# A two-layer diffusion backbone on eight cores: the last weight tiles of each projection are taken block by block, with block 0's postnorm between them

### What is the reference?

```python
for i in range(2):                       # for xp and, with its own modulation, for xs
    h = rmsnorm(x, g[0]) * (1 + sc_m) + sh_m
    m = fourier_mix(h) @ w_out if i == 0 else attention(h) @ w_out
    x = x + gt_m * rmsnorm(m, g[1])      # postnorm of the mixer
    f = rmsnorm(x, g[2]) * (1 + sc_f) + sh_f
    d = (silu(f @ w_gate) * (f @ w_up)) @ w_down
    x = x + gt_f * rmsnorm(d, g[3])      # postnorm of the FFN
```

### What does the change do?

The last two weight tiles of a two-block projection are both loaded; all their block-0 groups are done, then block 0's postnorm is emitted, then the block-1 groups of those two tiles. Block 1's postnorm is deferred as before. This holds for both kinds of projection; with one block the order is as it was. In the down projection `bg_step`, which emits queued side work, is no longer called for the last two tiles.

```diff
+        def finish_blocks_cb(msb, sq, gtg, nblk):
+            def after_blk(blk, first):
+                if first and nblk == 2:
+                    postnorm_apply(blk, msb, sq, gtg)
+                else:
+                    set_tails([blk], msb, sq, gtg)
+            return after_blk
+
-        def proj_w8(wdram, idxs, rhs_fn, blks, evac_fn):
-            for jp, widx in enumerate(idxs):
+        def proj_w8(wdram, idxs, rhs_fn, blks, evac_fn, after_blk, skew=2):
...
+            if len(blks) == 2 and skew:
+                for jp in range(n - skew):
+                    do(jp, load(jp), blks)
+                held = {}
+                for jp in range(n - skew, n):
+                    held[jp] = load(jp)
+                    do(jp, held[jp], [blks[0]])
+                after_blk(blks[0], True)
+                for jp in range(n - skew, n):
+                    do(jp, held[jp], [blks[1]])
+                after_blk(blks[1], False)
...
         def ffn(l, cd, blks):
...
+            if len(blks) == 2:
+                for dc in range(6):
+                    down(dc, dload(dc), blks)
+                    bg_step()
+                held = {dc: dload(dc) for dc in (6, 7)}
+                for dc in (6, 7):
+                    down(dc, held[dc], [blks[0]])
+                after_blk(blks[0], True)
+                for dc in (6, 7):
+                    down(dc, held[dc], [blks[1]])
+                after_blk(blks[1], False)
...
-            set_tails(blks, msb, sq, gtg)
```

More of the change, by code:

```diff
@@ L512, in postnorm_apply, with load, do @@
                 stt(xT[c, cs], tmp, gtg[c:c + 1], xT[c, cs], ALU.mult, ALU.add)
-        def proj_w8(wdram, idxs, rhs_fn, blks, evac_fn):
-            for jp, widx in enumerate(idxs):
+        def finish_blocks_cb(msb, sq, gtg, nblk):
[6 more added lines that the diff above has]
+        def proj_w8(wdram, idxs, rhs_fn, blks, evac_fn, after_blk, skew=2):
+            idxs = list(idxs)
+            blks = list(blks)
+            n = len(idxs)
+            def load(jp):
                 slot = w8.next()
-                dma_in("pool", slot, wdram[widx].rearrange("p (a b c) -> p a b c", a=2, b=8))
+                dma_in("pool", slot, wdram[idxs[jp]].rearrange("p (a b c) -> p a b c", a=2, b=8))
+                return slot
+            def do(jp, slot, bl):
                 for a in range(2):
                     oc = 2 * jp + a
-                    for blk in blks:
+                    for blk in bl:
                         bank = nb()
@@ L524, in proj_w8 @@
                         evac_fn(bank, oc, blk)
+            if len(blks) == 2 and skew:
[9 more added lines that the diff above has]
+                after_blk(blks[1], False)
+            else:
+                for jp in range(n):
+                    do(jp, load(jp), blks)
+                for i, blk in enumerate(blks):
+                    after_blk(blk, False)
         def ffn(l, cd, blks):
@@ L568, in ffn, with dload, down @@
             gtg = dvv(l, cd, 3)
-            for dc in range(8):
+            after_blk = finish_blocks_cb(msb, sq, gtg, len(blks))
+            def dload(dc):
                 slot = wd.next()
                 dma_in("pool", slot, dW[l * 8 + dc].rearrange("p (a b) -> p a b", a=NFC))
-                for blk in blks:
+                return slot
+            def down(dc, slot, bl):
+                for blk in bl:
                     bank = nb()
@@ L576, in ffn @@
                     postnorm_evac(bank, dc, blk, gtg, msb, sq)
-                bg_step()
-            set_tails(blks, msb, sq, gtg)
+            if len(blks) == 2:
[9 more added lines that the diff above has]
+                after_blk(blks[1], False)
+            else:
+                for dc in range(8):
+                    down(dc, dload(dc), blks)
+                    bg_step()
+                after_blk(blks[0], False)
             A.release(m0)
@@ L661, in fourier @@
             proj_w8(fwW, range(4), lambda ic, blk: fT[ic, blk * 512:(blk + 1) * 512], range(2),
-                    lambda bank, oc, blk: postnorm_evac(bank, oc, blk, gtg, msb, sq))
-            set_tails(range(2), msb, sq, gtg)
+                    lambda bank, oc, blk: postnorm_evac(bank, oc, blk, gtg, msb, sq),
+                    finish_blocks_cb(msb, sq, gtg, 2))
             A.release(m0)
@@ L840, in attention @@
             proj_w8(owW, range(4), lambda ic, blk: OT[ic, blk * 512:(blk + 1) * 512], qblks,
-                    lambda bank, oc, blk: postnorm_evac(bank, oc, blk, gtg, msb, sq))
-            set_tails(qblks, msb, sq, gtg)
+                    lambda bank, oc, blk: postnorm_evac(bank, oc, blk, gtg, msb, sq),
+                    finish_blocks_cb(msb, sq, gtg, len(qblks)))
             A.release(m0)
```

### Where does the old version spend its time?

How to read it: one execution, slowest core, us unless ns; L and a number is a source line. 1 busy time by engine, 2 the same in 40 slices (tenths; PEclk the granted TensorE clock), 3 DMA queues, 4 the chain that set the end, 5 groups by cost and what they waited for, 6 DMA issues and landing times.

```text
span 1870.1 us, 28588 instructions; the slowest of 8 cores (1851.2 to 1870.1 us)
## 1 busy us (share of the span) xinstructions
PE 1522.9 (81%) x8312; PEld 718.1 (38%) x8312; DVE 583.7 (31%) x1244; ACT 654.7 (35%) x1147; POOL 123.0 (7%) x238
## 2 busy tenths in 40 slices
PE   0299877999968868868896869999678797699994
PEld 0055322444423634433343324444235443244441
DVE  0211325221033156742207351210333572512104
ACT  2400154111244257757413551112442365411121
POOL 1011000110000011101110000001000000000000
PEclk9999987999978966678897969999789758799997
DMA  7699121784462599766884205434327402144332
GB/s 167 190 217 183 31 45 24 135 135 82 78 101 40 85 152 164 129 132 129 146 142 159 46 1 96 74 70 77 57 36 177 105 2 46 22 85 75 68 69 90
DMA packets 46952, 180.59 MB, mean 97 GB/s; under 512 B 5712, under 2 KB 9808, under 8 KB 43728
## 3 DMA queue, kind: packets, MB, share of 16 engines
q0 software_dynamic: 33264, 143.01, 44.8%
q1 hardware_dynamic: 13536, 35.75, 5.7%
HBM read 298.67 MB, written 14.68 MB: 168 GB/s over the span
## 4 chain that ended last, share of the span: by engine, by line
PE 67%; DMA 12%; DVE 11%; ACT 6%; issue 3%; DVEq 0%; ACTq 0%; SPq 0%; POOLq 0%
PE ps L298 67%; ACT arena L320 5%; DVE arena L346 5%; DVE arena L323 4%; DMA arena<-BM 4%; DMA arena<-xtok_s 2%; DMA v_p<-arena 2%; DMA arena<-xtok_p 2%; DVE arena L335 1%; DMA kT_p<-arena 1%; DMA arena<-vW 1%; ACT L320 1%; DVE arena L353 1%; DMA arena<-dW 1%; DMA arena<-gT 1%
## 5 line engine op out<-in xcount | busy, mean ns | idle before, releaser
L298 PE MATMUL ps<-arena 128*128 128x512 bf16 (+5 forms) x8216 | 1515.9, 345 | 318.2 <-ACT arena L320 164.7
L298 PEld LDWEIGHTS ps<-arena 128*128 128x128 bf16 (+1 forms) x8216 | 711.2, 104 | 1122.4 <-issue 493.7
L320 ACT ACTIVATE arena<-ps 128x512 bf16<-128x512 f32 (+3 forms) x670 | 371.9, 575 | 961.9 <-PE ps L298 954.1
L320 ACT ACTIVATE arena<-arena 128x512 bf16<-128x512 f32 (+4 forms) x402 | 241.5, 627 | 183.0 <-DVE arena L346 87.5
L323 DVE TENSOR_TENSOR arena<-arena,ps 128x512 bf16<-128x512 f32 x154 | 105.4, 687 | 395.4 <-PE ps L298 391.8
L323 DVE TENSOR_TENSOR arena<-arena 128x512 f32<-128x512 f32 (+1 forms) x120 | 78.1, 651 | 403.0 <-ACT arena L320 402.6
L346 DVE SCALAR_TENSOR_TENSOR arena<-arena 128x512 f32<-128x512 f32 (+1 forms) x208 | 144.7, 726 | 47.4 <-ACT arena L320 34.1
L323 DVE TENSOR_TENSOR arena<-ps,arena 128x512 f32<-128x512 f32 (+1 forms) x224 | 96.6, 460 | 119.3 <-PE ps L298 84.1
L362 POOL DMA_DIRECT2D arena<-guW x88 | 46.5, 528 | 724.4 <-PE ps L298 724.4
L353 DVE CAST arena<-ps 128x256 bf16<-128x256 f32 (+1 forms) x96 | 48.4, 511 | 90.9 <-PE ps L298 90.6
L335 DVE TENSOR_SCALAR arena<-arena 128x256 bf16<-128x256 bf16 (+2 forms) x58 | 26.4, 476 | 105.7 <-ACT arena L320 103.9
(11 more groups left out here) (18 smaller groups left out, 32.1 us busy)
## 6 DMA issues: line engine op xcount, KB each, us to landing
arena<-guW POOLq DMA_DIRECT2D x88, 512.0 KB, 5.8
arena<-adaW POOLq DMA_DIRECT2D x48, 512.0 KB, 10.8
arena<-dW POOLq DMA_DIRECT2D x32, 704.0 KB, 8.4
arena<-BM POOLq DMA_DIRECT2D x16, 1024.0 KB, 11.4
arena<-dft2k POOLq DMA_DIRECT2D x4, 2048.0 KB, 14.3
arena<-xtok_s SPq DMA_DIRECT2D x16, 512.0 KB, 3.7
arena<-qkW POOLq DMA_DIRECT2D x16, 512.0 KB, 13.5
arena<-xT_s SPq DMA_DIRECT2D x1, 4096.0 KB, 19.6
```

Of the source, the lines that this page charges most:

```text
L298: S.add("pe", lambda e: e.matmul(out.ap, lhsT=lhsT.ap, rhs=rhs.ap, start=start, stop=stop), reads=[lhsT, rhs], writes=[out])
L320: S.add("act", lambda e: e.activation(out=out.ap, in_=in_.ap, func=func, **kw), reads=rd, writes=wr)
```

### How long did it take before?

| what | value |
| --- | --- |
| measured time, median of 2 | 1868.16 us (1867.33 to 1869.01) |
| the profiled execution's own time | 1871.63 us |
| span of its slowest core (core 5) | 1870.1 us |
| TensorE matmul busy | 1522.9 us, 81% |
| ScalarE, VectorE busy | 654.7 us (35%), 583.7 us (31%) |
| chain that ended last | PE 67%, DMA 12%, DVE 11%, ACT 6% |
| mean granted TensorE clock, core 5 | 0.876 |
| TensorE's waits for ScalarE | 164.7 us, 106 times |

### Did it help?

Run time went down by 2.6%.

The changed kernel takes 1819.49 us against 1868.51 us for the kernel before, medians of 11 and 10 runs; the ratio is 0.9738 with a 95% interval of 0.9714 to 0.9763, so it is 49.0 us faster.

What follows compares the result with a forecast made beforehand. It took the fixed-order ScalarE and VectorE chain from block 0's statistics to bound each join; gains of 3 x 6.1 + 2 x 8.4 + 8.8 = 44 us, taken as 42, gave 1826 us, range 1816 to 1841.

Steps and rivals of the forecast that it cites:

- the chain bounds the join: At each two-block join, ScalarE and VectorE work in fixed order, starting with block-0 statistics, bounds the stretch where matmuls stop.
- VectorE is idle during the projections: Nothing else lies in VectorE's way, so the first multiply comes about 8.8 us earlier (down) or 6.1 us (w8).
- the rest of the chain keeps its order and follows: At the joins, everything after block 0's first multiply was to keep its order and move earlier with it.
- TensorE wait until block 1 has gone through the next prenorm too: At joins, TensorE was to do little but small statistics sums until both blocks passed postnorm and the next prenorm.
- the bubble: At each join, block-0 statistics must wait for the eviction just begun, about 0.7 us, formerly covered by a block-1 group.
- 0.4 us off each of two joins: At down joins, squares queued behind the block-1 evictions take back some 0.4 us, leaving 8.4 of 8.8 us.
- 2 us off for a transfer: A DMA wait behind a join may absorb a little, so 42 us was taken instead of 44.
- the three deductions: Amounts taken off the gain: the statistics' wait at each join, queued squares at down joins, and a possible DMA wait.
- The 6.1 us: Predicted advance of the first multiply after each w8 projection, from four held groups of 6.9 us less the bubble.
- The way to a slower kernel: Granted clock drops to half for held block-1 groups: 49 us lost against 44 won, 1873 us; slower by over 2%, 0.02.

### Why was the prediction right, and which of its terms was off?

**The main cause.** The kernel went from 1868.5 to 1819.5 us because at each of six joins between stages the chain of ScalarE and VectorE work that keeps TensorE idle now starts before the last block-1 matmul groups instead of behind them. Over all cores the six joins fell from 328.6 to 279.2 us, which is the whole gain. The chain itself kept its length: from block 0's first multiply to the first matmuls of the next stage it took 35.11 us behind an FFN in both kernels (35.76 and 35.25 us behind the attention projection). What runs inside it now is the held matmul groups, the block-1 groups of the last two weight tiles: 2 x 4.75 = 9.5 us behind an FFN's down projection and four groups, 6.9 us, behind a Fourier or attention projection (`proj_w8`). 3 x 9.5 + 3 x 6.9 = 49.2 us, and the joins lost 49.5 us.

**That it is the overlap and not the order of the matmuls.** With the groups in the new order but block 0's postnorm deferred as before, the ratio to the kernel before was 0.9982 (0.994 to 1.0025) and the six joins took 328.4 us, 0.2 us less than before. With one held tile instead of two the joins gained 24.5 us, half.

**The mechanism as forecast.** I said that the chain bounds the join, that VectorE is idle during the projections and could begin at once, and that the rest of the chain keeps its order and follows. The trace bears out each: VectorE was busy 0.00 us in the last 19 us of the down projection before, and is now busy 7.05 us of the first 11 us of the chain, beside matmuls at a granted clock of 1.00, and from there the chain takes the 35.11 us of before. The Trainium skill's page "Perfetto Trace Analysis", section "Optimization Strategy", advises to interleave stretches that different engines limit and to look how the dependency behind a gap can be made to start sooner; this change does the second, and the trace agrees with 9.5 us at one FFN join. One detail was wrong and costs nothing in the sum: I had TensorE wait until block 1 has gone through the next prenorm too, but it waits only for the sums of that prenorm. In the changed kernel matmuls resume at 1332.53, and VectorE applies block 1's prenorm from 1334.72.

**The term that was mis-sized: the bubble.** The forecast charged 0.7 us at each join, 4.2 us in all, for the statistics waiting on the eviction that has only just begun. It cost nothing: from that eviction to the first multiply it is 4.58 us in the changed kernel and was 4.59 in the one before. The statistics are eight sums of some 0.216 us each (4.75 us for 22 matmuls), and only the eighth needs the last square; the seven others, 1.5 us, cover it. In the changed kernel's FFN join the last square ends at 1293.44 and the eighth sum starts at 1294.09, 0.65 us later, so nothing waited. With the sums reordered so that the last square is needed first, the wait appeared: TensorE idle 0.84 us, the first multiply 1.00 us later, and 5.7 us more over six joins. What a consumer waits for has to be read chunk by chunk, not for the tile as a whole.

That exposed wait is longer than the 0.7 us of the forecast, which counted little more than the square. In the run with the reordered sums the last matmul of the group starts at 1290.51, the square runs from 1290.98 to 1291.58, and the first sum starts at 1291.72: 1.22 us from matmul to sum, where in an unbroken stream it is 0.22. So the 1.00 us are 0.26 us before the square starts, 0.60 us of square and 0.14 us until the sum starts. The Trainium skill's page "TensorE: Matmul & The Clock Gate", section "Step-by-step: what each phase is for", says that in a stream the drain of one matmul overlaps the fill of the next, and that an isolated matmul cannot hide its drain. No run here measures a drain by itself.

**The smaller terms.** I took 0.4 us off each of two joins for the squares of block 0's new x, which queue on ScalarE behind block 1's evictions. They do queue, but they caught up: seven ran back to back in 3.74 us, and the eighth still had to wait 0.50 us for VectorE. That term is nil: both FFN joins gained the full 9.5 us. I also took 2 us off for a transfer behind a join that might absorb an earlier start. No such wait shows: TensorE's own waits for transfers came to 6.2 us before and 5.0 us after on the profiled cores. The rest of the kernel, 1531.8 us before and 1533.8 after (median of the cores), stayed within the spread of the cores, some 19 us, so an absorption of 2 us can't be ruled out by it. So 42 us were forecast and 49 came: the three deductions, 4.2, 0.8 and 2 us, make up the 7 us. The sum without them, 49.2 us, is what was measured. (The 6.1 us that I gave each Fourier or attention join should have been 6.9 - 0.7 = 6.2.)

**The way to a slower kernel.** As a way to a slower kernel, 1873 us, I had named a bubble that drops the granted clock to half for the held groups. It did not happen: the two held evictions stand 4.74 us apart, as at full clock, and the window from 1294 to 1305 us shows 1.00. The clock fell to 0.50 only afterwards, when TensorE had single sums to do, as it did in the kernel before.

### What carries over to other kernels?

Where a stage ends in a serial chain on other engines, count what lies between the chain's first possible start and its actual one: independent matmuls moved behind that start are won at their full length, as long as the chain outlasts them (here 9.5 us inside 35.1 us; more than two tiles were not tried). Check first that the chain's engine is idle there, and test the idea by moving the work without starting the chain, which should win nothing. When a reduction over chunks follows their producer closely, sum the latest chunk last: here that alone hid 1.0 us per join.

A part of the join is left. At the FFN join of the changed kernel block 0's input to the next stage is complete at 1318.45 (1313.09 + 5.36), and matmuls resume at 1332.53, because block 1's postnorm and its sums stand ahead of them in the order of emission. No run here moves those matmuls ahead of them.

### What did the runs show of the hardware?

ScalarE's squares from SBUF took 0.63 us each, and when their inputs were waiting one started every 0.52 us (seven in 3.74 us), so that two overlap by 0.1 us; VectorE delivers a chunk every 1.46 us, so a queue of them caught up. TensorE showed a granted clock of 1.00, its 2.4 GHz level, through the held groups, and fell to 0.50, its 1.2 GHz level, after it had only single sums to do; in the 19 us after matmuls resumed the clock was 0.93 after the change and 0.92 before, so at this join the change did not alter the recovery.
